# First stage of a two-layer trunk kernel: four token-tile buffers, modulation rows spread by TensorE, reordered loads, later gate projections

## What was changed

Rows of bias and gain are loaded into one partition; TensorE spreads them with a ones row (bias as the first matmul of each accumulation, gain into two banks). The first shift halves go from PSUM by ScalarE, the scale halves by VectorE in one operation each. Tiles have four buffers; the first two wait for chunk 2 of `ada_w`, the third for chunk 3. The lambda constants are computed behind the front. Gates are projected, and taken by ScalarE and VectorE, in the steps that a table gives. The load of `wV` goes into space beside the attention's buffers, in the attention's block 8. The diff, cut to its core:

```diff
-    xt = [AR.f32(D), AR.f32(D)]
+    xt = [AR.f32(D), AR.f32(D), *gate_bc]
+    off_wR = AR.top
+    wR = AR.bf16(8, 512)
+    wV = wR
     accS = AR.f32(8, 130)
-    wV = AR.view(AR.ap[:, off_kg1:off_kg1 + 2048].bitcast(BF16), (8, 512))
+    GATES = {6: ([], [0]), 7: ([], [1]), 8: ([2], [3]), 9: ([], [4]), 10: ([5], [6]), 11: ([], [7]), 12: ([8], [9])}
+    GATES.update({s: ([], [s - 3]) for s in range(13, 19)})
 def sync_program():
-        sp.dma_start(out=adab, in_=adab_d[0, 0:2048].rearrange("(n c) -> n c", c=512).partition_broadcast(128)).then_inc(sem["ada_b"], 16)
-        sp.dma_start(out=gain_bc, in_=ng_d[0].partition_broadcast(128)).then_inc(sem["ada_b"], 16)
+        sp.dma_start(out=gC, in_=qkg_d.rearrange("w (a c) -> w a c", c=32).partition_broadcast(128)).then_inc(sem["cv"], 16)
+        sp.dma_start(out=gain_row[0:1, :], in_=ng_d[0:1, :]).then_inc(sem["ada_b"], 16)
+        sp.dma_start(out=adab[0:1, :, :], in_=adab_d[0:1, 0:2048].rearrange("o (n c) -> o n c", c=512)).then_inc(sem["ada_b"], 16)
         for t in range(18):
-            q.wait_ge(sem["x_sq"], t - 1)
-            q.wait_ge(sem["m2"], t - 1)
-            sp.dma_start(out=xt[t % 2], in_=src).then_inc(sem["n_x"][t % 2], 16)
-            if t == 1:
+            q.wait_ge(sem["m2"], t - 3)
+            if t == 0:
+                q.wait_ge(sem["ada_w"][2], 16)
+            if t == 2:
+                q.wait_ge(sem["ada_w"][3], 16)
+            sp.dma_start(out=xt[t % 4], in_=src).then_inc(sem["n_x"][t % 4], 16)
+            if t == 2:
                 ... (cosT, sinT, lamb, sublnT)
 def tensor_front(pe, q):
+        q.wait_ge(sem["vones"], 4)
+        q.wait_ge(sem["ada_b"], 32)
+        for i in range(2):
+            ins = pe.matmul(bank(6 + i), lhsT=ones_row[0:1, :], rhs=gain_row[0:1, i * 512:(i + 1) * 512], start=True, stop=True)
+        ins.then_inc(sem["gain"], 1)
         q.wait_ge(sem["cs"], 3)
         for n in range(4):
+            if n == 3:
+                q.wait_ge(sem["gain"], 3)
+            for r in range(2):
+                pe.matmul(bank(2 * n + r), lhsT=ones_row[0:1, :], rhs=adab[0:1, n, :], start=True, stop=False)
             q.wait_ge(sem["ada_w"][n], 16)
-            for r in range(2):
+            for r in (1, 0):
                 for k in range(8):
-                    ... start=(k == 0), stop=(k == 7))
+                    ... start=False, stop=(k == 7))
-            for g, b, name in ((0, b0, None), (1, b0 + 1, "f_qk"), (2, 5, "f_vm"), (3, 6, "f_gm")):
+            for g, b, name in ((0, b0, None), (1, b0 + 1, "f_qk"), (2, 5, "f_vm")):
+                if g == 1:
+                    for i in gates:
+                        gate(i)
+        def gate(i):
+            q.wait_ge(sem["wA"][3], 16)
+            q.wait_ge(sem["f_g"], i)
+            for k in range(8):
+                ins = pe.matmul(bank(6), lhsT=hT[:, k, CTX + i * 128:CTX + (i + 1) * 128], rhs=wA[:, k, 1536:2048], start=(k == 0), stop=(k == 7))
+            ins.then_inc(sem["f_gm"], 1)
             if 1 <= s < 19:
-                project(s - 1)
+                project(s - 1, gates_at(s, 0))
+            for i in gates_at(s, 1):
+                gate(i)
 def scalar_program():
+        for n in range(2):
+            for r in (1, 0):
+                q.wait_ge(sem["ada_mm"], 2 * n + 2 - r)
+                act.copy(out=Sh0[r][:, n * 512:(n + 1) * 512], in_=bank(2 * n + r)).then_inc(sem["mods_s"], 1)
 def vector_program():
-                dve.tensor_tensor(out=dst, in0=bank(2 * n + r), in1=adab[:, n, :], op=ALU.add).then_inc(sem["mods"], 1)
-                    dve.scalar_tensor_tensor(out=dst, in0=dst, scalar=1.0, in1=gain_bc[:, cols], op0=ALU.add, op1=ALU.mult).then_inc(sem["mods"], 1)
+                dve.scalar_tensor_tensor(out=G0[r][:, cols], in0=bank(4 + 2 * n + r), scalar=1.0, in1=gain_bc[:, cols], op0=ALU.add, op1=ALU.mult).then_inc(sem["mods"], 1)
 def gpsimd_program():
+            if B == 8:
+                q.wait_ge(sem["r_mm"], 8)
+                pool.dma_start(out=wV, in_=ewin_r[:, :, 2560:3072]).then_inc(sem["wGV"][1], 16)
 def gpsimd_hgrn(pool, q, load_wB, load_out0):
-        pool.dma_start(out=wV, in_=ewin_r[:, :, 2560:3072]).then_inc(sem["wGV"][1], 16)
```

More of the change, by code:

```diff
@@ L101, in build @@
     adaw_r = [adaw_d[l].rearrange("(k p) n -> p k n", p=128) for l in range(2)]
-    names = """stage ident identB cv cs  ada_b ada_mm mods fconst fd lam_exp vones
+    names = """stage identB cv cs  ada_b ada_mm gain mods mods_s fconst fd vones
         x_sq x_rs m1 m2 xT hT_ev f_qk f_vm f_gm f_sq f_ab f_red f_rs f_tab f_sum f_out f_R f_Rev f_v f_ge f_g
         score expd pv ep_ev ep e_pow e_y e_tp e_out r_w r_b r_mm r_ev
-        bconst bmask b_pool b_dve lb_exp g_pj g_ac g_si v_pj v_cp q_mm f_mm gA scan st subd sm_d small small1 wE abE gB qgd kgp kgw qgw kgT kgt_ev
+        bconst bmask b_dve lb_exp g_pj g_ac g_si v_pj v_cp q_mm f_mm gA scan st subd sm_d small small1 wE abE gB qgd kgp kgw qgw kgT kgt_ev
         a_mm a_sb o_mm o_sq o_ss o_r o_y y_tp y_ev
-        w_o0 w_C w_Da w_Db w_o1 k_con k_rows r_st k_G om x_g x_a x_sq1 x_e x_rs1 x_mod x_m T_mm T_ev
+        w_o0 w_C w_Da w_Db w_o1 k_con k_rows k_G om x_g x_a x_sq1 x_e x_rs1 x_mod x_m T_mm T_ev
         c_v c_g c_u c_gv c_sg c_gl c_gu c_gp c_ms c_vn c_s c_y c_tp c_yT
@@ L112, in build @@
     sem = {n: nc.alloc_semaphore(n) for n in names}
-    for n, k in (("ada_w", 4), ("n_x", 2), ("wA", 4), ("wB", 2), ("wGV", 2), ("u_mm", 2), ("upd", 2), ("mid", 2), ("n_x1", 3), ("x1_st", 3)):
+    for n, k in (("ada_w", 4), ("n_x", 4), ("wA", 4), ("wB", 2), ("wGV", 2), ("u_mm", 2), ("upd", 2), ("mid", 2), ("n_x1", 3), ("x1_st", 3)):
         sem[n] = [nc.alloc_semaphore("%s%d" % (n, i)) for i in range(k)]
@@ L183, in build @@
     G0[1], Sh0[1] = AR.f32(D), AR.f32(D)
+    gain_row = AR.f32(D)
+    ones_row = AR.f32(128)
     AR.top = P_TOP + 2 * SEQ
     Et = [AR.bf16(2, 512) for _ in range(3)]
-    accS = AR.f32(8, 130)
     ep_f = AR.f32(4, 128)
@@ L215, in build @@
     qg = [[AR.bf16(16, 192) for _ in range(2)] for _ in range(2)]
-    off_kg1 = AR.top + 2 * 1728
     off_kg0 = AR.top
     kg = [[AR.bf16(18, 192) for _ in range(2)] for _ in range(2)]
-    wV = AR.view(AR.ap[:, off_kg1:off_kg1 + 2048].bitcast(BF16), (8, 512))
+    assert P_TOP + 2 * SEQ + 2 * 1536 <= off_wR and off_wR + 2048 <= P_TOP + 2 * SEQ + 4 * 1536
     vtok = AR.bf16(18, 512)
@@ L319, in groups_of, with gates_at @@
         return 0 if t >= 2 else 8
+    GATES = {6: ([], [0]), 7: ([], [1]), 8: ([2], [3]), 9: ([], [4]), 10: ([5], [6]), 11: ([], [7]), 12: ([8], [9])}
+    GATES.update({s: ([], [s - 3]) for s in range(13, 19)})
+    def gates_at(s, part):
+        return GATES[s][part] if s in GATES else []
     def qk_bank(t):
@@ L409, in sync_program @@
         q.wait_ge(sem["r_ev"], 6)
-        sp.dma_start(out=rows_d, in_=rowR[0:1, :, :]).then_inc(sem["r_st"], 16)
-        q.wait_ge(sem["r_st"], 16)
+        sp.dma_start(out=rows_d, in_=rowR[0:1, :, :]).then_inc(sem["bconst"], 16)
+        q.wait_ge(sem["bconst"], 16 * 6)
         stage_end(sp, q, 2)
@@ L478, in tensor_front @@
     def tensor_front(pe, q):
+        q.wait_ge(sem["vones"], 4)
[3 more added lines that the diff above has]
+        ins.then_inc(sem["gain"], 1)
         q.wait_ge(sem["cs"], 3)
         for n in range(4):
+            if n == 3:
+                q.wait_ge(sem["gain"], 3)
+            for r in range(2):
+                pe.matmul(bank(2 * n + r), lhsT=ones_row[0:1, :], rhs=adab[0:1, n, :], start=True, stop=False)
             q.wait_ge(sem["ada_w"][n], 16)
-            for r in range(2):
+            for r in (1, 0):
                 for k in range(8):
-                    ins = pe.matmul(bank(2 * n + r), lhsT=(cs0, cs1)[r][:, k, :], rhs=wada[n][:, k, :], start=(k == 0), stop=(k == 7))
+                    ins = pe.matmul(bank(2 * n + r), lhsT=(cs0, cs1)[r][:, k, :], rhs=wada[n][:, k, :], start=False, stop=(k == 7))
                 ins.then_inc(sem["ada_mm"], 1)
@@ L492, in transposed @@
             q.wait_ge(sem["hT_ev"], t)
+            if t == 0:
+                q.wait_ge(sem["mods_s"], 4)
             for k in range(8):
@@ L495, in transposed, with project @@
             ins.then_inc(sem["xT"], 1)
-        def project(t):
+        def project(t, gates):
             b0 = qk_bank(t)
@@ L501, in project @@
             q.wait_ge(sem["f_ab"], t - 1)
-            for g, b, name in ((0, b0, None), (1, b0 + 1, "f_qk"), (2, 5, "f_vm"), (3, 6, "f_gm")):
-                if t < 2 and g in (0, 3):
+            if t == 0:
+                q.wait_ge(sem["mods"], 4)
+            for g, b, name in ((0, b0, None), (1, b0 + 1, "f_qk"), (2, 5, "f_vm")):
+                if t < 2 and g == 0:
                     continue
+                if g == 1:
+                    for i in gates:
+                        gate(i)
                 q.wait_ge(sem["wA"][g], 16)
@@ L873, in scalar_program @@
         q = Queue(act)
-        q.wait_ge(sem["cv"], 16)
```

(63 more changed lines are left out.)

46 lines of the change are left out of this document (21 added, 25 removed).

## The computation

```python
def adaln(cond, w, b):
    m = jnp.matmul(jax.nn.silu(cond), w) + b
    return jnp.split(m, 3, axis=-1)

def modulate(t, gain, shift, scale):
    return rms_norm(t, gain) * (1 + scale) + shift

def even_layer(x, ctx, c, c_ctx, ...):
    shift, scale, gate = adaln(c[:, None, :], ada_w, ada_b)
    shift_c, scale_c, gate_c = adaln(c_ctx, ada_w, ada_b)
    # x (8, 2048, 1024), ctx (8, 256, 1024), w_in (1024, 4608)
    pl = split_cols(jnp.matmul(modulate(x, norm_g, shift, scale), w_in), EVEN_SPLITS)
    pc = split_cols(jnp.matmul(modulate(ctx, norm_g, shift_c, scale_c), w_in), EVEN_SPLITS)
    k_c = attn_heads(pc[1], qk_gain[1])              # rms_norm of each head of 64
    q_l = attn_heads(pl[0], qk_gain[0], rope) * q_scale
    k_l = attn_heads(pl[1], qk_gain[1], rope)
    # v: pc[2], pl[2]; differential softmax attention over 2304 keys gives o_al
    # HGRN2 scans on pl[4..7], pc[4..7]: its values are column group 5 of w_in
    y = jnp.concatenate([attn_out(o_al) * jax.nn.silu(pl[3]), hgrn_out(o_bl) * jax.nn.silu(pl[8])], axis=-1)
    return x + gate * jnp.matmul(y, w_out), ctx
# then odd_layer (gMLP and gated convolution) on the result
```

## Where the time went without the edit

| what | before |
| --- | --- |
| time, median of 3 runs (lowest to highest) | 1231.44 us (1227.93 to 1252.16) |
| time of the profiled execution | 1230.9 us |
| its span, slowest core (all cores) | 1229.8 us (1213.1 to 1229.8) |
| granted TensorE clock, mean of a core | 0.935 to 0.941 |
| PE busy | 1029.6 us, 84% |
| ACT busy | 714.3 us, 58% |
| DVE busy | 671.5 us, 55% |
| POOL busy | 479.8 us, 39% |
| read and written in HBM | 100.30 MB, 16.79 MB |

### One profiled run, no edit

The page is one execution under the profiler, slowest core; times in us unless marked ns, Lnnn a source line. Parts: engine busy times, 40 slices in busy tenths (PEclk is TensorE's granted clock), DMA queues, the critical chain, the costliest instruction groups (busy, mean ns, idle before and its releaser), DMA issues.

```text
span 1229.8 us, 22803 instructions; the slowest of 8 cores (1213.1 to 1229.8 us)
## 1 busy us (share of the span) xinstructions
PE 1029.6 (84%) x7568; PEld 538.8 (44%) x7568; DVE 671.5 (55%) x1079; ACT 714.3 (58%) x1108; POOL 479.8 (39%) x549
## 2 busy tenths in 40 slices
PE   0568998799999999949977777676689888899998
PEld 0234444455555556614433435344344444444443
DVE  0438788243443443335567879785565665343455
ACT  0157887799989999918776878762243443211100
POOL 2035556211111000003276665663467777332233
PEclk9879999899999999969998979795799999999999
DMA  9961210474554000020050110009952230910068
GB/s 176 159 135 52 69 52 18 53 101 54 78 68 64 2 2 1 2 35 1 1 50 4 12 17 2 1 6 167 189 153 104 103 103 35 165 24 1 1 205 290
DMA packets 58484, 84.79 MB, mean 69 GB/s; under 512 B 17409, under 2 KB 43649, under 8 KB 58241
## 3 DMA queue, kind: packets, MB, share of 16 engines
q0 software_dynamic: 40848, 33.75, 20.7%
q1 hardware_dynamic: 17522, 49.59, 13.6%
HBM read 100.30 MB, written 16.79 MB: 95 GB/s over the span
## 4 chain that ended last, share of the span: by engine, by line
PE 59%; DVE 10%; ACT 9%; DMA 8%; issue 7%; POOL 5%; ACTq 0%; DVEq 0%; POOLq 0%; SPq 0%
PE psum L551 13%; PE psum L540 7%; PE psum L775 6%; PE psum L823 5%; PE psum L837 4%; PE psum L808 4%; PE psum L758 4%; DMA arena<-ada_w 3%; PE psum L511 3%; DMA arena<-x 3%; PE psum L631 3%; PE psum L604 2%; PE psum L622 2%; PE psum L613 2%; DMA arena<-odd_w_in 1%
## 5 line engine op out<-in xcount | busy, mean ns | idle before, releaser
L954 ACT ACTIVATE arena<-psum 128x1024 bf16<-128x1024 f32 x288 | 270.9, 1051 | 22.7 <-PE psum L540 22.1
L551 PE MATMUL psum<-arena 128*128 128x129 bf16 x2304 | 186.4, 222 | 9.6 <-DVE arena L1228 7.0
L551 PEld LDWEIGHTS psum<-arena 128*128 128x128 bf16 x2304 | 132.4, 98 | 80.5 <-issue 80.2
L511 PE MATMUL psum<-arena 128*128 128x512 bf16 x544 | 125.4, 390 | 0.0
L540 PE MATMUL psum<-arena 64*128 64x512 bf16 x576 | 113.9, 389 | 2.2 <-ACTq L463 1.3
L1537 POOL TENSOR_TENSOR arena<-arena 128x4 f32<-128x4 f32 x16 | 20.3, 1272 | 210.7 <-DVE arena L1254 210.7
L775 PE MATMUL psum<-arena 128*128 128x512 bf16 x384 | 88.2, 387 | 17.0 <-ACT arena L1083 17.0
L604 PE MATMUL psum<-arena 128*128 128x512 bf16 (+1 forms) x320 | 80.3, 401 | 10.8 <-ACT arena L972 9.4
L1695 POOL TENSOR_TENSOR arena<-arena 128x512 bf16<-128x512 f32 (+1 forms) x40 | 48.8, 1221 | 90.3 <-ACT arena L1021 90.3
L511 PEld LDWEIGHTS psum<-arena 128*128 128x128 bf16 x544 | 54.0, 101 | 63.6 <-issue 6.6
L1228 DVE COPY arena<-psum 128x390 f32<-128x390 f32 (+1 forms) x48 | 21.9, 513 | 99.0 <-PE psum L551 99.0
(11 more groups left out here) (199 smaller groups left out, 1969.3 us busy)
## 6 DMA issues: line engine op xcount, KB each, us to landing
arena<-x SPq DMA_DIRECT2D x48, 512.0 KB, 4.4
arena<-ada_w POOLq DMA_DIRECT2D x12, 1024.0 KB, 13.2
x<-arena SPq DMA_DIRECT2D x16, 512.0 KB, 3.1
out<-arena SPq DMA_DIRECT2D x16, 512.0 KB, 5.8
arena<-odd_w_in POOLq DMA_DIRECT2D x7, 1024.0 KB, 31.3
arena<-even_w_in POOLq DMA_DIRECT2D x6, 1024.0 KB, 50.9
arena<-even_w_in POOLq DMA_DIRECT2D x12, 256.0 KB, 8.2
arena<-ada_b SPq DMA_DIRECT2D x8, 256.0 KB, 6.6
```

Of the source, the lines that this page charges most:

```text
L511: ins = pe.matmul(bank(b), lhsT=hT[:, k, t * 128:(t + 1) * 128], rhs=wA[:, k, g * 512:(g + 1) * 512], start=(k == 0), stop=(k == 7))
L551: ins = pe.matmul(acc(m, t)[:, 0:129], lhsT=Et[n % 3][:, m, t * 128:(t + 1) * 128], rhs=vaug[:, j, h, 0:129], start=(j == 0 and s % 3 == 0 ...
L954: act.activation(out=Et[n % 3], in_=psum[:, b:b + 2, :], func=AF.Exp).then_inc(sem["expd"], 1)
```

## Measured

New time over old: 0.9857, so faster.

The changed kernel takes 0.9857 times the time of the kernel before (95% interval 0.9827 to 0.9888), or about 1213 us (1211.81 and 1213.59 us in the two runs in which both dies kept their clock; in two others one die's granted clock was about 0.84, and the kernel took 1284.52 and 1294.78 us, which the comparison leaves out). The profiled execution took 1213.59 us, with a span of 1212.5 us on the slowest core, which was core 3 as before. Faster, by 1.4%: the range held it, but the saving is 17 to 18 us and not the 27 us forecast.

The account below looks back on a forecast made before the run. The front was taken to wait for bytes up to about 77 us, then to be bound by busy TensorE. Sum: 1231.4 - 20 (front) + 0.5 (lambda constants) - 8 (wV load) = 1204 us; range 1192 to 1219 in 8 cases of 10.

Parts of the forecast that it names:

- 20 in the front: Front, up to the attention's first matmul: ends about 20 us earlier, by an earlier start with the pace unchanged.
- The start waits for bytes: Front up to about 77 us: DMA engines saturated at 154 to 192 GB/s; last ada_w chunk near 36 instead of 46.6 us.
- The third tile is projected near 60 us instead of near 79: Start of the front: fewer bytes ahead of the first steps bring the third tile's projection to near 60 us.
- Loads in the order of use give 6 us: Start of the front: holding 1 MB of context tiles back behind ada_w is worth 6 us.
- It then waits for the q weights, no longer for tiles: At the third tile's projection, near 60 us: the wait left is for the q weights, no longer for tiles.
- The pace of TensorE stays that of before, 152 us: Front from about 77 to 229 us: TensorE busy 134.6 of 152.3 us, same work left, deferred gates included.
- The lambda constants cost half a microsecond: Behind the front: the lambda constants put there add about half a microsecond.
- The load of wV, the weights of the HGRN values, off the chain is worth 8 us: Start of the HGRN stage: 10.96 us of the chain is this load; loading it earlier gives back about 8 us.
- The way to the other side: Front: shared DMA engines, third tile's projection only 8 us earlier, gates pile onto TensorE; about 1216 us; within 2% had 0.40.

## Afterwards

### Why the direction was right and the forecast saving too large

The kernel became 1.4% faster (about 17.6 us) because its front ends 12.3 us earlier (mean over the cores of one profiled execution each; the attention's first matmul, called first scores below, moved from 226.8 to 214.5 us) and the value projections of the HGRN stage no longer wait for their weights (7 us at that point, about 3 us at the end of the kernel). Two parts carry the front's gain, each measured by taking it back alone. The four tile buffers: with two again, in a kernel with every gate projection in the step of before, the front ended 9.6 us later. The bytes: with the 1.5 MB of spread rows loaded again, and nothing else changed, it ended 7.8 us later. A third part works against them, the deferred gate projections: with every gate in the step of before, and the rest of the change kept, the front ended 5.2 us earlier, at 209.3 us, and the kernel ran at 0.9817 of before instead of 0.9857 (intervals that just overlap; the steps concerned were shorter on all eight cores). 9.6 + 7.8 - 5.2 = 12.2 us, next to the 12.3 measured; the agreement is closer than figures from single executions, and from two different kernels, can promise.

The forecast was 27 us: 20 in the front, all of them by the third tile, 8 at the load of wV, less half a microsecond. It fell short in two terms. By the third tile (tile 2) 10.8 us were won, and behind the first scores 2.9. In the stretch between, forecast unchanged, two effects that the prediction did not have nearly cancelled: the buffers gave 7.3 us there, the deferral took 5.2. That the time lies in the range is so in part luck.

Point by point:

- *The start waits for bytes, and the last chunk of ada_w comes near 36 us, the first transposes near 45.* Right: 36.9 and 45.9 us.
- *The third tile is projected near 60 us instead of near 79.* Wrong, and this is the step that failed first. It was projected at 72.2 us, against 81.6 before, not 79 (slowest cores), and its transposes moved from 76.7 to 65.9 us as a mean over the cores, 10.8 us. The prediction took off the bytes that the change removes or puts later, and forgot those that it brings forward: four buffers let tiles 3 to 6 be loaded between 40 and 65 us, beside the weights. The v weights landed at 62.4 us as a mean over the cores, later than the 59.7 of before; with two buffers and the rest of the start kept they landed at 51.1. Between 50 and 64 us those tiles took 45.9% of the DMA engines' time, and TensorE waited 10.8 us for the v weights. The Trainium skill, DMA: Bandwidth & Descriptors, section "Issuing engines are not separate DMA queues", says that DMAs of different issuing engines end up on the same 16 DMA engines and interleave there; this trace agrees, for with tile 3 and all behind it held until the v weights had landed, these were used at 57.7 instead of 63.3 us. That kernel was still not faster (0.9890): ScalarE's program takes tile 3 before it evicts tile 1, and waited 15.2 us for the held load, so that the third tile came 1.6 us later; and in the six steps behind it the granted clock was 0.91 to 0.92, which took most of the other 2.6 us.
- *Loads in the order of use give 6 us.* Wrong. The hold makes the modulation ready 7.5 us earlier, but without the two holds the front ended at the same time (214.3 against 214.5 us). Early modulation is of no use while the projection weights behind it are still on their way.
- *It then waits for the q weights, no longer for tiles.* Half right. It waited for the v weights, and for the q weights only in the kernel without the holds.
- *The pace of TensorE stays that of before, 152 us.* The figure came out (150 us), the reasoning did not: two effects cancel that the prediction set to nothing. The four buffers took away ScalarE's waits for tile loads, 15.1 us in eight waits before; with two buffers again, and the gates in the step of before, the front ended 9.6 us later (218.9 against 209.3), 7.3 of them in the steps behind the third tile (some 1.6 of these go with a lower granted clock, an estimate). The deferral then took 5.2 us of this back. The prediction had read TensorE's 88% busy as its being the limit, so that moving its work about would neither gain nor lose.
- *Why the deferral costs.* In the early steps TensorE was not always the limit, since ScalarE, VectorE and GpSimd set some of them: the six steps from the third tile's transposes to the ninth's took 42.6 us with two gates in them and 44.8 us with five, so that a gate cost 0.7 us there. In the later steps TensorE was the limit, or nearly so: a step with two gates took 11.2 to 11.5 us against 7.8 to 9.4, and the six steps behind the ninth tile's transposes 57.3 us with nine gates against 49.7 with six, 2.5 us for a gate. Of these 1.7 are its matmuls, the rest mostly waits until VectorE had emptied the gates' one PSUM bank. Work was moved from where it was nearly free to where it was not.
- *The lambda constants cost half a microsecond.* Right: TensorE's idle time ahead of the first scores grew from 1.28 us to 1.68 us, and it is VectorE's last constant that ends it now.
- *The load of wV, the weights of the HGRN values, off the chain is worth 8 us.* Right at the place, too much at the end. With the load alone put back, the last value projection came 6.8 us later, counted from the first scores. Up to the last matmul, six kernels with the early load took 985.0 us on average (983.0 to 986.4), two without it 988.2 (987.2 and 989.1): 3.2 us. About 2.5 us of the gain are lost again between the first output projection and the start of the odd layer's convolution: 183.0 us there as a mean of the two, 185.5 of the six. The granted clock accounts for nearly all of it (below).
- *The way to the other side* was put as the third tile's projection only 8 us earlier and deferred gates piling onto TensorE, at 1216 us. That is close to what happened (9.4 us earlier, 5.2 us lost to the gates, 1213 us), and it deserved to be the likeliest case, though it too lacked the 7.3 us that the buffers gave behind the third tile.

The clock in the stretch from the first output projection to the odd layer's convolution, two cores of the kernel before (0 and 3) and two of the changed one (4 and 3); length, busy us of PE, PEld, DVE, ACT, POOL, clock, DMA share, GB/s:

```profile
860.00:1041.70 181.70, 153.82 (x871) 76.74 (x887) 108.60 (x159) 69.16 (x111) 130.11 (x87) 0.99 0.40 114
866.60:1053.20 186.60, 160.71 (x889) 78.13 (x890) 109.41 (x159) 69.44 (x111) 130.03 (x87) 0.96 0.42 112
846.70:1028.70 182.00, 153.73 (x871) 76.72 (x887) 110.80 (x159) 69.16 (x111) 129.59 (x87) 0.99 0.40 112
845.00:1032.50 187.50, 160.92 (x889) 77.71 (x890) 109.34 (x159) 69.47 (x111) 129.57 (x87) 0.97 0.40 112
```

A core of either kernel takes 182 us at a granted clock of 0.99, and 187 to 188 at 0.96 or 0.97. Over all eight cores of all eight kernels the length follows the time at the lower clock level (correlation 0.98), by 0.48 us for each microsecond of it. That time was 6.1 us on average in the two kernels with the late load of wV and 10.7 in the six with the early one, so 4.6 us more, which makes 2.2 of the 2.5 us. Why the clock is lower there after an early load, no run tells; it stays open.

Sum: 10.8 us by the third tile, 1.5 us in the pace (7.3 gained by the buffers and 5.2 lost by the deferral would be 2.1; each figure is from one execution), and 2.9 us behind the first scores make 15.2 us as a mean over the cores; the slowest core's span fell by 17.3 us (1229.8 to 1212.5).

### What to carry to other kernels

Deferring work pays only where the engine that does it sets the step it leaves, and has room in the step it goes to; read both steps, not the busy share of the stage, and read them on several cores, with the granted clock beside them. Deeper prefetch takes DMA time at the very start, where weights are on their way: count the bytes that a change brings forward as well as those that it removes, up to the moment at which each load is needed. Before one load is held for another, look at which comes first in the program of every engine that waits for them, because an engine that runs in order stops at the held one. Not tried here: a second PSUM bank for the deferred gates, or four buffers whose early loads are fewer (say tile 3 at once and tiles 4 to 6 behind the v weights).

### What the runs showed of the hardware

A byte written by the weights' loads, which turn f32 into bf16 on the way, was dearer than a byte of a tile: between 50 and 64 us 1.01 MB of weights took 53.3% of the DMA engines' time and 2.08 MB of tiles 45.9%, so 7.4 us for each MB against 3.1 us. The weights' packets were also smaller (998 packets for 1.01 MB, against 620 for 2.08 MB), and no run tells the two causes apart. TensorE's spreading of rows by a one-partition f32 matmul was cheap: two such matmuls of 512 columns (four records) took 1.98 us at the full granted clock. What the lower clock level costs shows in the stretch from the first output projection to the odd layer's convolution: 0.48 us for each microsecond at 1.2 instead of 2.4 GHz, over 64 cores of eight executions.
